# In the load queue, page numbers read ahead of the wait and value pages issued ahead of key pages

### Which function is being tuned?

```python
def fox_sample(q, k, v, logf, ck, cv, clogf, page_table):
    ...
    k_past = ck[page_table].reshape(DB, past, H, Dh)
    v_past = cv[page_table].reshape(DB, past, H, Dh)
    ...
    o = fox_attend(q, cum_new, q_pos, k_all, v_all, cum_kT, k_pos)
    return o.reshape(DB, T, H * Dh)
```

### Which lines change?

In `load_k` and `load_v` the address, with the register read of the page number, is now formed ahead of the wait for the place. In the slot loop the loop over the value pages now stands ahead of the loop over the key pages.

```diff
             def load_k(n):
+                src = k_pages[bass.ds(page_id(n), 1), :, :].rearrange("a p n -> p (a n)")
                 if n >= KSLOT:
                     sp.wait_ge(kfr, n - KSLOT + 1)
-                src = k_pages[bass.ds(page_id(n), 1), :, :].rearrange("a p n -> p (a n)")
                 sp.dma_start(kpage[:, n % KSLOT, :], src).then_inc(kin[n % KSLOT], 16)
 
             def load_v(n):
                 m = NPROJ + n
+                src = v_pages[bass.ds(page_id(n), 1), :, :].rearrange("a p n -> p (a n)")
                 sp.wait_ge(vfr, m - VSLOT + 1)
-                src = v_pages[bass.ds(page_id(n), 1), :, :].rearrange("a p n -> p (a n)")
                 sp.dma_start(vpage[:, m % VSLOT, :], src).then_inc(vin[m % VSLOT], 16)
...
-                    for g in range(NPAGES - KSLOT):
-                        if KEY_AT[g] == slot:
-                            load_k(g + KSLOT)
                     for m in range(NPROJ + NPAGES - VSLOT):
                         if VAL_AT[m] == slot:
                             if m + VSLOT < NPROJ:
                                 load_p(m + VSLOT)
                             else:
                                 load_v(m + VSLOT - NPROJ)
+                    for g in range(NPAGES - KSLOT):
+                        if KEY_AT[g] == slot:
+                            load_k(g + KSLOT)
```

### Where does the old version spend its time?

The page is one execution under the profiler, slowest core; times in us unless marked ns, Lnnn a source line. Parts: engine busy times, 40 slices in busy tenths (PEclk is TensorE's granted clock), DMA queues, the critical chain, the costliest instruction groups (busy, mean ns, idle before and its releaser), DMA issues.

```text
span 2680.7 us, 45393 instructions
## 1 busy us (share of the span) xinstructions
PE 2567.0 (96%) x18526; PEld 2355.4 (88%) x18526; DVE 1659.4 (62%) x1948; ACT 967.1 (36%) x1837; POOL 1526.9 (57%) x871
## 2 busy tenths in 40 slices
PE   7898999999789999999999999998999999999999
PEld 4676666666579899999999999998989999999998
DVE  5566666666654666666666663344466666666665
ACT  4366656665654422222222241111342222222223
POOL 2865666756415866666666652221487666666661
PEclk9999999999899999999999999999999999999999
DMA  8766787767851112111111111110211111211112
GB/s 281 228 217 241 265 279 263 242 219 241 294 175 52 48 49 63 49 48 48 56 48 48 56 40 48 48 47 20 60 48 56 48 48 48 60 52 48 48 53 83
DMA packets 240574, 292.35 MB, mean 109 GB/s; under 512 B 12995, under 2 KB 193316, under 8 KB 240246
## 3 DMA queue, kind: packets, MB, share of 16 engines
q1 hardware_dynamic: 216658, 271.40, 31.5%
q10 hardware_dynamic: 23572, 17.12, 2.0%
q0 software_dynamic: 144, 1.05, 0.1%
HBM read 268.28 MB, written 21.28 MB: 108 GB/s over the span
## 4 chain that ended last, share of the span: by engine, by line
PE 78%; POOL 7%; DMA 5%; DVE 4%; ACT 3%; issue 2%; SPq 1%; ACTq 0%; DVEq 0%; POOLq 0%
PE PS L2034 31%; PE PS L1603 10%; PE PS L1962 7%; PE PS L2126 6%; PE PS L2127 6%; PE PS L2125 6%; POOL kpage L846 3%; DMA kpage<-in_cache_k 2%; PE PS L1820 2%; PE PS L1759 2%; PE PS L1821 2%; PE PS L1822 2%; DMA vpage<-in_cache_v 1%; PE PS L1723 1%; PE PS L1998 1%
## 5 line engine op out<-in xcount | busy, mean ns | idle before, releaser
L819 POOL TENSOR_TENSOR w_lo<-raw,w_hi 128x1024 fp32r<-128x1024 f32 (+2 forms) x98 | 243.2, 2483 | 643.1 <-ACT w_hi L1508 280.9
L2034 PE MATMUL PS<-a_all,wb 128*128 128x258 f32 x3488 | 572.3, 284 | 10.5 <-POOL wb L979 3.9
L2034 PEld LDWEIGHTS PS<-a_all,wb 128*128 128x128 f32 x3488 | 486.6, 190 | 12.1 <-POOL wb L979 4.3
L2628 DVE TENSOR_TENSOR x_res<-PS,x_res 128x1032 f32<-128x1032 f32 (+2 forms) x400 | 399.5, 1015 | 73.8 <-PE PS L2127 64.0
L846 POOL TENSOR_TENSOR kpage<-kpage,q_bc 128x1024 f32<-128x1024 f32 x128 | 306.6, 2412 | 123.6 <-DMA kpage<-in_cache_k 89.9
L2034 PE MATMUL PS<-c_lo,wb 128*128 128x258 f32 x1744 | 352.5, 283 | 0.0
L2126 PE MATMUL PS<-wb,w_hi 128*128 128x344 f32 x960 | 308.0, 321 | 0.0
L2127 PE MATMUL PS<-wb,w_lo 128*128 128x344 f32 x960 | 307.8, 321 | 0.0
L2125 PE MATMUL PS<-wb,w_hi 128*128 128x344 f32 x960 | 305.7, 318 | 0.0
L2034 PEld LDWEIGHTS PS<-c_lo,wb 128*128 128x128 f32 x1744 | 271.8, 190 | 0.0
L1603 PE MATMUL PS<-a_all,w_hi 128*128 128x344 f32 x1152 | 213.4, 321 | 0.4 <-ACT rinv L1108 0.4
(11 more groups left out here) (351 smaller groups left out, 5615.0 us busy)
## 6 DMA issues: line engine op xcount, KB each, us to landing
kpage<-in_cache_k SPq DMA_DIRECT2D x128, 512.0 KB, 4.6
vpage<-in_cache_v SPq DMA_DIRECT2D x128, 512.0 KB, 5.0
raw<-in_w_ffn_in SPq DMA_DIRECT2D x88, 512.0 KB, 4.3
raw<-in_w_ffn_out SPq DMA_DIRECT2D x44, 512.0 KB, 3.5
raw<-in_attn_w_qkvf SPq DMA_DIRECT2D x24, 512.0 KB, 5.3
vpage<-in_attn_w_qkvf SPq DMA_DIRECT2D x24, 512.0 KB, 5.2
raw<-in_conv_w_in SPq DMA_DIRECT2D x24, 512.0 KB, 3.7
out<-raw ACTq DMA_DIRECT2D x16, 512.0 KB, 7.5
```

The source lines that it names most:

```text
L819: gp.tensor_tensor(w_lo[s][:, 0:kts, 0:cols], raw[s][:, 0:kts, 0:cols], w_hi[s][:, 0:kts, 0:cols].bitcast(F32), ALU.subtract).then_inc(w_l ...
L2034: ins = pe.matmul(out[:, b, :], w[:, k, :], h[:, k, x, b * (HN // 2):(b + 1) * (HN // 2)], start=k == 0 and n == 0, stop=k == HK - 1 and n ...
L2628: ins = dve.tensor_tensor(x[:, at:at + n, :], src, x[:, at:at + n, :], ALU.add)
```

### How long did it take before?

| | before |
| --- | --- |
| median of 3 runs | 2687.33 us (2685.76 to 2690.74) |
| profiled execution | 2682.45 us, span 2680.7 us |
| TensorE busy | 2567.0 us, 96% |
| VectorE, GpSimd busy | 1659.4 us (62%), 1526.9 us (57%) |
| chain that ended last: PE, POOL, DMA, SyncE's queue | 78%, 7%, 5%, 1% |
| of that chain: load of key pages, load of value pages | 2%, 1% |
| GpSimd idle for the load of a key page | 89.9 us, 42 times |
| TensorE's matmuls idle for the load of a cache value page | 46.2 us, 26 times |

### What did the forecast say?

While pages load, TensorE was taken to set the pace, the chain crossing to key loads and GpSimd's products. Terms of 7 us less, 20 us more and 7 us less made 6 us more: 2693 us, range 2670 to 2714.

### Faster or slower?

Run time went up by 0.57%.

The changed kernel takes 2700.64 us (median of 6 runs, 2698.19 to 2707.86) against 2686.61 us of the kernel before, measured beside it: a ratio of 1.0057, 95% interval 1.0041 to 1.0072. It is slower by about 15 us.

A forecast was written before the change was run, and what follows sets the result against it.

The forecast's parts named there:

- the sum: Page-load stage: read ahead 7 us less, keys' delay 20 us more, values 7 us less; together 6 us more.
- The read ahead: SyncE's load queue: reading the page number before the wait saves 0.7 us at perhaps ten crossings, 7 us less.
- The keys' delay: SyncE's queue: keys now stand behind waits for TensorE; five sites, one for most pairs, at 4 us, 20 us more.
- The way from the key to TensorE: GpSimd takes pages and the next pair's low parts in one order, so the keys' delay reaches TensorE; within the 20 us.
- The values' gain: SyncE's queue: value loads no longer behind the keys' 127.6 us of waits; five crossings, about 1.5 us each, 7 us less.
- The way to the other side: GpSimd's idle time absorbs the keys' delay, both savings stand, 14 us: 2673 us; faster by over 0.2% had chance 0.35.

### Why was the prediction right?

The forecast was slower, 2693 us in a range of 2670 to 2714; measured were 2700.64 us. The sign held, and so did the mechanism in its main step: keys wait behind TensorE. The call was weak, though: slower had a chance of 0.45, the sum was 6 us or 0.2%, and the range held both ways out. The main cause is the order: with values ahead of keys, and nothing else changed, the kernel took 2710.55 us against 2684.36 us, 0.96% longer. With the number read ahead, and nothing else changed, it took 2679.44 us, 0.22% less.

**The read ahead: forecast 7 us less, measured 6 us less (3 to 9).** The forecast took 0.7 us from a place coming free to the issue, at ten waits on the chain. In part the agreement is luck: on the chain before only six loads left so soon (0.57 to 0.73 us) after their place came free, and with the read ahead 0.14 to 0.16 us are left of it, so that 0.55 us at six sites make 3 us. Where the rest was saved isn't shown. Where loads stand back to back they still leave 1.1 us apart, as forecast.

**The keys' delay: forecast 20 us, measured 27 us.** This is the mis-sized term: five sites, one for most pairs, at 4 us each. To price it alone, values got a fourth place (with half of the forget bias left out for room), so that TensorE waited for value pages 2.6 us at most in sum; there values first cost 1.00% over keys first. On the chain of the changed kernel ten of fifteen key loads left 1.1 to 2.6 us after TensorE's product with a value page, where before none of ten had waited for one. So the sites were twice as many, and each cost less, some 2.7 us if 27 us are spread over ten.

What makes up the delay was told too narrowly. The forecast spoke of keys that stand behind the wait for TensorE. With four value places, that wait put ahead of the keys and the value loads left behind them cost 0.40%, 11 us of the 27. The other 16 us, by subtraction, belong to the value loads in front of the key. Extra reads of the same queue time in their place, without a transfer, left GpSimd idle for keys as long as values first did (129.1 and 129.4 us), but they also held up the values, and a key lands later behind value loads (5.1 us for 4.6), so the shares of queue and transfer stay open.

The way from the key to TensorE was forecast through GpSimd, which takes pages and the low parts of the next pair in one order. The trace agrees, and shows a further link: after, a key load that left at 598.06 us kept GpSimd waiting until 603.27, and its next low part, done at 608.02, released a weight load in SyncE's queue, behind which stood the value page that TensorE waited for until 613.96. At other sites the delay went on through VectorE's sum of the page, as at 588.75 us, with TensorE following at 590.62.

The key loads left only after the wait for TensorE, though their own places were mostly free: the queue's waits for VectorE fell from 127.6 to 52.2 us. The page DMA: Bandwidth & Descriptors of the Trainium skill says, in Anatomy of one DMA (told there for loads issued by GpSimd), that a semaphore wait happens on the issuing sequencer before dispatch. The trace agrees for SyncE.

**The values' gain: forecast 7 us, by estimate 6 us.** With the read ahead alone TensorE's idle time for cache value pages was 39.3 us, in the changed kernel 23.1 us; the read ahead itself had taken it down from 46.2 us, which its own term holds already. A fourth value place took it from 39.3 to 2.6 us and saved 14.5 us, 0.4 us for each us of idle time; at that price 16.2 us are worth 6 us. It is an estimate from these runs, not a run of its own, and an upper one, since the fourth place shortened GpSimd's wait for keys too.

**The sum.** 27 less 6 less 6 is 15 us, as measured, though the 27 us come from a kernel with a fourth place, and the intervals leave some 5 us either way. Forecast were 6 us, short mostly by the keys' term.

**The way to the other side** was that GpSimd's idle time absorbs the keys' delay. It didn't: that idle time lay in front of the very key loads, and grew from 89.9 to 136.6 us.

### What carries over to other kernels?

In one queue, order the loads by what their lateness costs and by when they can go, not by slot: a load that must wait holds up all behind it, and here keys that left 1.1 to 2.6 us after a product that they didn't need cost some 27 us, while of each us of idle time for values at most 0.4 us was on the path, by estimate. A read of an address that needs no place goes ahead of the wait for the place: that alone gave 0.22%. Look for other waits ahead of the critical load: before, six of the ten key loads on the chain stood behind the load of a projection weight. Moving the projection weight's load behind the page loads, together with the read ahead, gave 2671.06 us, 0.52% under the kernel before. An idle engine is no slack if its idle time is the wait for the thing you delay.

### What was not expected?

The queue's own instruction time matters beside loads that land 4.6 us after their issue: one further read of a page number at each issue, about 0.55 us, cost 0.69%, 18 us, over 256 page loads. The Trainium skill, page DMA: Bandwidth & Descriptors, section Issuing engines are not separate DMA queues, calls the time to initiate a DMA usually small relative to the DMA itself. Here the pitch of 1.1 us for a load with a register address stands beside a landing of 4.6 to 5.2 us, about a quarter of it, and the run with the further read shows it on the path.

An order of GpSimd's work that freed it of 37 us of its idle time for a store, by taking the sum of the prompt's value rows two slots later, was some 15 us slower; no run here explains it.
